# Expert rows gathered as each head is picked, with ten row slots and a third of the value rows summed on TensorE

## The diff under test

- The experts of a head are picked as soon as that head is ranked (`pick_step` works on one head). GpSimd waits for 16 experts at a time in place of 128. VectorE chooses two heads of the first tile before its first row; the other six are chosen between its u rows, one step after every fourth row. The second tile's heads are chosen between the first tile's v rows.
- The tokens are stored by rows after the first head's scores in place of after the eighth's.
- There are ten row slots in place of six; the four new ones lie in another buffer.
- Every third v row (j % 3 == 2, 42 of 128) is summed on TensorE: ScalarE writes a diagonal matrix of the row's weights (one per token), and TensorE multiplies it with the row and accumulates in two PSUM banks, which VectorE adds to its own sum at the end of the tile. GpSimd waits for the engine that read the slot last.

The core of the diff (the old `pick_step` body, the semaphores' declarations and small buffers are cut):

```diff
@@ -40,7 +40,8 @@
 NEG = -1.0e30
 PANEL = 256
 RING = 5
-ROWS = 6
+ROWS = 10
+DIAGS = 4
 BANKS = 4
+def on_tensor(j):
+
+    return j % 3 == 2
+
+
+def tensor_rows(t, j):
+
+    return t * sum(on_tensor(i) for i in range(128)) + sum(on_tensor(i) for i in range(j))
+
+
+def vector_rows(t, table, j):
+
+    v = 128 - tensor_rows(0, 128)
+    mine = j if table == 0 else sum(not on_tensor(i) for i in range(j))
+    return t * (128 + v) + table * 128 + mine
+
+
 def peer_tensor(pe, cnt, sem, k, l):
@@ -2131,7 +2149,28 @@
                                       start=True, stop=True)
             ins.then_inc(sem.act_bank_filled, 1)
             cnt.next("act_bank")
-    store_features_tensor(pe, cnt, sem, k, k.xn2)
+        if j == 1:
+            store_features_tensor(pe, cnt, sem, k, k.xn2)
+
+    for t in range(2):
+        banks = []
+        for half in range(2):
+            pe.wait_ge(sem.dve_bank_free, cnt["dve_bank"] + half + 1)
+            banks.append(k.bank["dve"][(cnt["dve_bank"] + half) % BANKS])
+        mine = [j for j in range(128) if on_tensor(j)]
+        for j in mine:
+            n = gather_count(l, t, 1, j)
+            slots = len(k.gather)
+            d = l * tensor_rows(2, 0) + tensor_rows(t, j)
+            pe.wait_ge(sem.diagonal_row_ready, d + 1)
+            pe.wait_ge(sem.row_gathered[n % slots], 16 * (n // slots + 1))
+            for half in range(2):
+                ins = pe.matmul(banks[half], k.diag[:, d % DIAGS, :], k.gather[n % slots][:, half * 512:half * 512 + 512],
+                                  start=(j == mine[0]), stop=(j == mine[-1]))
+            ins.then_inc(sem.row_used_tensor, 1)
+        pe.wait_ge(sem.row_used_tensor, l * tensor_rows(2, 0) + tensor_rows(t + 1, 0))
+        pe.nop().then_inc(sem.dve_bank_filled, 2)
+        cnt.next("dve_bank", 2)
 
     pe.wait_ge(sem.experts_summed, cnt.next("experts_summed"))
             act.wait_ge(sem.act_bank_free, BANKS + cnt["act_bank"])
             act.nop().then_inc(sem.head_scores_ready, 1)
             cnt.next("head_scores_ready given")
-    store_features_scalar(act, cnt, sem, k, k.zt)
-    act.nop().then_inc(sem.token_rows_ready, 1)
-    cnt.next("token_rows_ready given")
+        if j == 1:
+            store_features_scalar(act, cnt, sem, k, k.zt)
+            act.nop().then_inc(sem.token_rows_ready, 1)
+            cnt.next("token_rows_ready given")
     for t in range(2):
         act.wait_ge(sem.best_ready, cnt.next("best_ready"))
         act.activation(k.gate[:, t], k.gate[:, t], ACT.Exp).then_inc(sem.gate_exp_ready, 1)
@@ -2176,6 +2216,17 @@
         act.wait_ge(sem.dots_ready, cnt.next("dots_ready"))
         act.activation(k.hdot, k.hdot, ACT.Gelu).then_inc(sem.gelu_ready, 1)
         act.wait_ge(sem.gelu_ready, cnt.next("gelu_ready given"))
+        act.wait_ge(sem.row_weights_ready, cnt.next("row_weights_ready"))
+        for j in range(128):
+            if on_tensor(j):
+                d = l * tensor_rows(2, 0) + tensor_rows(t, j)
+                if d >= DIAGS:
+                    act.wait_ge(sem.row_used_tensor, d - DIAGS + 1)
+                act.activation(k.diag[:, d % DIAGS, :], k.ident, ACT.Copy, scale=k.hdot[:, j:j + 1]
+                               ).then_inc(sem.diagonal_row_ready, 1)
+        act.wait_ge(sem.diagonal_row_ready, l * tensor_rows(2, 0) + tensor_rows(t + 1, 0))
+        act.nop().then_inc(sem.row_weights_read, 1)
+        cnt.next("row_weights_read given")
 
 
 def top16(dve, cnt, sem, k, values, index, scores):
-def pick_step(dve, cnt, sem, k, l, t, step):
-
-    if step < 2:
...
+def pick_step(dve, cnt, sem, k, l, t, h):
+
+    flat = k.flat[:, h, :]
+    dve.tensor_scalar(k.rank[:, 0], flat, 4, None, ALU.logical_shift_right)
+    dve.tensor_scalar(k.rank[:, 1], flat, 15, None, ALU.bitwise_and).then_inc(sem.dve_done, 1)
+    dve.wait_ge(sem.dve_done, cnt.next("dve_done"))
+    dve.tensor_copy(k.rankf, k.rank).then_inc(sem.dve_done, 1)
+    dve.wait_ge(sem.dve_done, cnt.next("dve_done"))
+    iota = k.c2["iota16"].unsqueeze(1).to_broadcast([P, 32, 16])
+    rk = k.rankf.rearrange("p s k -> p (s k)").unsqueeze(2).to_broadcast([P, 32, 16])
+    dve.tensor_tensor(k.hot.rearrange("p s k c -> p (s k) c"), rk, iota, ALU.is_equal).then_inc(sem.dve_done, 1)
+    dve.wait_ge(sem.dve_done, cnt.next("dve_done"))
+    keys = k.tif[:, 2 * h:2 * h + 2, :].unsqueeze(2).to_broadcast([P, 2, 16, 16])
+    dve.tensor_tensor(k.hot, k.hot, keys, ALU.mult).then_inc(sem.dve_done, 1)
+    dve.wait_ge(sem.dve_done, cnt.next("dve_done"))
+    dve.tensor_reduce(k.key.rearrange("p s k -> p (s k)"), k.hot.rearrange("p s k c -> p (s k) c"), AX, ALU.add
+                      ).then_inc(sem.dve_done, 1)
+    dve.wait_ge(sem.dve_done, cnt.next("dve_done"))
     dve.scalar_tensor_tensor(k.key[:, 0, :], k.key[:, 0, :], float(NKEYS), k.key[:, 1, :], ALU.mult,
-                                      ALU.add).then_inc(sem.dve_done, 1)
-    dve.wait_ge(sem.dve_done, cnt.next("dve_done"))
-    dve.tensor_scalar(k.key[:, 0, :], k.key[:, 0, :], float(l * NKEYS * NKEYS), None, ALU.add).then_inc(sem.dve_done, 1)
-    dve.wait_ge(sem.dve_done, cnt.next("dve_done"))
-    dve.tensor_copy(k.expert[:, t, :], k.key[:, 0, :]).then_inc(sem.experts_ready, 1)
+                             ALU.add).then_inc(sem.dve_done, 1)
+    dve.wait_ge(sem.dve_done, cnt.next("dve_done"))
+    dve.tensor_scalar(k.expert[:, t, 16 * h:16 * h + 16], k.key[:, 0, :], float(l * NKEYS * NKEYS), None, ALU.add
+                      ).then_inc(sem.experts_ready, 1)
     dve.wait_ge(sem.experts_ready, cnt.next("experts_ready given"))
 
+
+def gate_start(dve, cnt, sem, k, t):
     best, gate = k.gmax, k.gate[:, t]
     dve.tensor_copy(best, gate[:, :, 0]).then_inc(sem.dve_done, 1)
     dve.wait_ge(sem.dve_done, cnt.next("dve_done"))
+def choose_step(dve, cnt, sem, k, l, t, step):
+
+    h, part = step // 4, step % 4
+    if part < 3:
+        rank_step(dve, cnt, sem, k, t, h, part)
+    else:
+        pick_step(dve, cnt, sem, k, l, t, h)
+
+
 def peer_vector(dve, cnt, sem, k, l):
 
-    for h in range(PEER_H):
+    slots = len(k.gather)
+    begun = 2
+    for h in range(begun):
         dve.wait_ge(sem.head_scores_ready, cnt.next("head_scores_ready"))
-        for step in range(3):
-            rank_step(dve, cnt, sem, k, 0, h, step)
-    for step in range(3):
-        pick_step(dve, cnt, sem, k, l, 0, step)
-    gate_step(dve, cnt, sem, k, 0)
+        for part in range(4):
+            choose_step(dve, cnt, sem, k, l, 0, 4 * h + part)
     dve.wait_ge(sem.token_rows_ready, cnt.next("token_rows_ready"))
-    slots = len(k.gather)
+    done = l * vector_rows(2, 0, 0)
     for t in range(2):
         for table in range(2):
             for j in range(128):
-                row_number = table * 128 + j
-                if t == 0 and row_number % 8 == 7:
-                    step = row_number // 8
-                    if step < 3 * PEER_H:
-                        rank_step(dve, cnt, sem, k, 1, step // 3, step % 3)
-                    elif step < 3 * PEER_H + 3:
-                        pick_step(dve, cnt, sem, k, l, 1, step - 3 * PEER_H)
-                    elif step == 3 * PEER_H + 3:
-                        gate_step(dve, cnt, sem, k, 1)
+                if table == t and j % 4 == 3:
+                    step = j // 4 + (4 * begun if t == 0 else 0)
+                    if t == 0 and step % 4 == 0 and step < 4 * PEER_H:
+                        dve.wait_ge(sem.head_scores_ready, cnt.next("head_scores_ready"))
+                    if t == 0 and step < 4 * PEER_H:
+                        choose_step(dve, cnt, sem, k, l, 0, step)
+                    elif t == 0 and step == 4 * PEER_H:
+                        gate_start(dve, cnt, sem, k, 0)
+                    elif t == 0 and step == 4 * PEER_H + 2:
+                        gate_step(dve, cnt, sem, k, 0)
+                if t == 0 and table == 1 and j % 4 == 3:
+                    choose_step(dve, cnt, sem, k, l, 1, j // 4)
+                if t == 1 and table == 0 and j == 7:
+                    gate_start(dve, cnt, sem, k, 1)
+                if t == 1 and table == 0 and j == 15:
+                    gate_step(dve, cnt, sem, k, 1)
+                if table == 1 and on_tensor(j):
+                    continue
                 n = gather_count(l, t, table, j)
+                if t == 1 and table == 0 and j == 0:
+                    dve.wait_ge(sem.row_weights_read, cnt.next("row_weights_read"))
                 dve.wait_ge(sem.row_gathered[n % slots], 16 * (n // slots + 1))
                 row = k.gather[n % slots]
                 if table == 0:
@@ -2292,17 +2357,25 @@
                 elif j == 0:
                     ins = dve.tensor_scalar(k.acc[:, t, :], row, k.hdot[:, j:j + 1], None, ALU.mult)
                 else:
-                    dve.wait_ge(sem.row_used, n)
+                    dve.wait_ge(sem.row_used, done + vector_rows(t, table, j))
```

(56 more changed lines are left out.)

## The program it belongs to

```python
def peer_ffn(z, wq, subkeys, u_tab, v_tab):       # B = 1, S = 256, D = 1024; 8 heads, K = 16
    zt = z.reshape(B * S // PEER_TOK_BLOCK, PEER_TOK_BLOCK, D)       # 2 tiles of 128 tokens
    def block(zb):
        q = (zb @ wq).reshape(PEER_TOK_BLOCK, Hp, 2, half)
        s = jnp.einsum('thpd,hpnd->thpn', q, subkeys).astype(jnp.float32)     # 128 keys each
        s_top, i_top = lax.top_k(s, K)
        cand = (s_top[:, :, 0, :, None] + s_top[:, :, 1, None, :]).reshape(PEER_TOK_BLOCK, Hp, K * K)
        score, flat = lax.top_k(cand, K)
        i1 = jnp.take_along_axis(i_top[:, :, 0], flat // K, axis=-1)
        i2 = jnp.take_along_axis(i_top[:, :, 1], flat % K, axis=-1)
        expert = i1 * PEER_NKEYS + i2
        gate = jax.nn.softmax(score, axis=-1)
        h = jnp.einsum('thkd,td->thk', u_tab[expert], zb).astype(jnp.float32)
        act = (gate * jax.nn.gelu(h, approximate=False)).astype(zb.dtype)
        return jnp.einsum('thk,thkd->td', act, v_tab[expert])
    return lax.map(block, zt).reshape(B, S, D)

def second_block(x, ...):
    for l in range(DEPTH):                        # DEPTH = 2
        ...
        x = x + merged @ w_out[l]
        x = x + peer_ffn(rmsnorm(x, ln2_w[l]), peer_wq[l], peer_subkeys[l], peer_u[l], peer_v[l])
    return rmsnorm(x, lnf_w)
```

## Baseline

| What | Before |
|---|---|
| Median of 3 runs | 4759.2 us (4756.39 to 4781.94) |
| Span of the profiled execution | 4781.6 us (it is the slowest of the 3 runs, 4781.94 us) |
| TensorE busy | 2737.0 us (57%) |
| VectorE busy | 2547.2 us (53%) |
| ScalarE busy | 581.8 us (12%) |
| GpSimd busy | 1275.6 us (27%) |
| Software DMA queue (the row gathers) | 538.77 MB, 31.3% of the 16 engines' span |
| Gathers issued (line 2327) | 1024, 512 for each layer |
| First gather of the first layer | 2419.6 us from the start |

### Profiler output for the unedited kernel

The page is one execution under the profiler, slowest core; times in us unless marked ns, Lnnn a source line. Parts: engine busy times, 40 slices in busy tenths (PEclk is TensorE's granted clock), DMA queues, the critical chain, the costliest instruction groups (busy, mean ns, idle before and its releaser), DMA issues.

```text
span 4781.6 us, 33533 instructions
## 1 busy us (share of the span) xinstructions
PE 2737.0 (57%) x12124; PEld 1911.1 (40%) x12124; DVE 2547.2 (53%) x4561; ACT 581.8 (12%) x1325; POOL 1275.6 (27%) x1081
## 2 busy tenths in 40 slices
PE   8998899998879978978900000007897970000000
PEld 3445444344568867857800000006885760000000
DVE  0126423301263234335488988884334468898887
ACT  1133011101301011015100000001103410000000
POOL 0001000000010000000067777770000007767775
PEclk9999999999979988989955555558988995555555
DMA  8223222122114431231569889992223228889997
GB/s 270 70 80 122 85 66 79 61 80 71 55 44 141 141 97 62 60 92 54 159 236 323 316 283 361 366 356 82 80 54 94 93 71 307 317 306 335 359 350 282
DMA packets 422891, 819.68 MB, mean 171 GB/s; under 512 B 25487, under 2 KB 288837, under 8 KB 422470
## 3 DMA queue, kind: packets, MB, share of 16 engines
q0 software_dynamic: 147744, 538.77, 31.3%
q1 hardware_dynamic: 268238, 271.75, 18.2%
q10 hardware_dynamic: 6744, 7.01, 0.5%
HBM read 816.37 MB, written 1.07 MB: 171 GB/s over the span
## 4 chain that ended last, share of the span: by engine, by line
PE 54%; POOL 17%; DVE 15%; issue 6%; DMA 5%; ACT 3%; SPq 0%; DVEq 0%; ACTq 0%; POOLq 0%
POOL main L2327 17%; PE bank L1145 10%; PE bank L1296 8%; PE bank L472 6%; PE bank L1225 5%; DVE main L2296 4%; PE bank L1458 4%; DMA main<-in_peer_u,ints 3%; PE bank L391 3%; PE bank L2115 2%; PE bank L1111 2%; PE bank L2041 2%; PE bank L1724 1%; DMA main<-in_peer_v,ints 1%; PE bank L2061 1%
## 5 line engine op out<-in xcount | busy, mean ns | idle before, releaser
L2327 POOL DMA_INDIRECT main<-in_peer_u,ints x512 | 620.3, 1212 | 1939.5 <-DVE ints L2242 1764.8
L2143 PE MATMUL bank<-tables,main 128*128 128x128 f32 x32 | 7.4, 424 | 1678.8 <-DVEq L2306 1678.8
L2296 DVE SCALAR_TENSOR_TENSOR main<-main,scratch 128x1024 f32<-128x1024 f32 x508 | 652.4, 1284 | 86.1 <-DMA main<-in_peer_v,ints 42.9
L2290 DVE CUSTOM_DVE_ANT_0 main<-main 128x1024 f32<-128x1024 f32 x512 | 619.7, 1225 | 118.9 <-DMA main<-in_peer_u,ints 109.3
L2143 PEld LDWEIGHTS bank<-tables,main 128*128 128x128 f32 x32 | 6.6, 227 | 1679.2 <-DVEq L2306 1679.2
L2327 POOL DMA_INDIRECT main<-in_peer_v,ints x512 | 609.2, 1190 | 208.4 <-issue 148.2
L1145 PE MATMUL bank<-main,ring 128*128 128x512 f32 (+1 forms) x1408 | 459.3, 489 | 11.1 <-ACT main L456 11.1
L1296 PE MATMUL bank<-xreg,ring 128*128 128x256 f32 (+1 forms) x1760 | 404.3, 388 | 6.8 <-DVE xreg L1266 6.8
L1296 PEld LDWEIGHTS bank<-xreg,ring 128*128 128x128 f32 (+1 forms) x1760 | 334.8, 193 | 58.7 <-issue 10.8
L1145 PEld LDWEIGHTS bank<-main,ring 128*128 128x128 f32 x1408 | 270.1, 192 | 200.3 <-issue 180.2
L985 POOL DMA_DIRECT2D main<-in_masks x2 | 1.3, 672 | 1216.8 <-DVEq L907 1216.8
(11 more groups left out here) (384 smaller groups left out, 4104.8 us busy)
## 6 DMA issues: line engine op xcount, KB each, us to landing
ring<-in_w_in SPq DMA_DIRECT2D x78, 1024.0 KB, 5.1
ring<-in_w_ada SPq DMA_DIRECT2D x48, 1024.0 KB, 5.2
ring<-in_w_up SPq DMA_DIRECT2D x44, 1024.0 KB, 5.1
ring<-in_w_out SPq DMA_DIRECT2D x16, 1024.0 KB, 5.1
ring<-in_w_down SPq DMA_DIRECT2D x16, 1024.0 KB, 5.1
ring<-in_peer_wq SPq DMA_DIRECT2D x16, 1024.0 KB, 5.5
ring<-in_nsa_ck_w SPq DMA_DIRECT2D x16, 512.0 KB, 6.0
ring<-in_nsa_cv_w SPq DMA_DIRECT2D x16, 512.0 KB, 7.0
```

The source lines that it names most:

```text
L2290: ins = dve.tensor_tensor_reduce(row, row, k.zt[:, t, :], 1.0, 0.0, ALU.mult, ALU.add, k.hdot[:, j:j + 1])
L2296: ins = dve.scalar_tensor_tensor(k.acc[:, t, :], row, k.hdot[:, j:j + 1], k.acc[:, t, :], ALU.mult, ALU.add)
L2327: pool.indirect_dma_start(k.gather[n % slots], None, rows, bass.IndirectOffsetOnAxis(ap=k.expert[:, t, j:j + 1], axis=0)).then_inc(sem.row ...
```

## A guess before measuring

Transfers were taken as the bound late in the gather stage, with VectorE adding to that in the first tile; 67 - 16 + 50 - 9 = 92 us a layer, 184 for both, gave 4759 - 184 = 4575 us, range 4505 to 4645.

## Measured

Run time went down by 4.7%.

| | Before | After |
|---|---|---|
| Median | 4767.0 us (4756.4 to 4781.9, 4 runs) | 4537.4 us (4529.3 to 4574.8, 4 runs) |
| Ratio to before | | 0.9532, 95% interval 0.949 to 0.9575 |
| Span of the profiled execution | 4781.6 us | 4542.1 us |
| TensorE / VectorE / GpSimd busy | 2737.0 / 2547.2 / 1275.6 us | 3142.5 / 2349.1 / 1221.7 us |

The account below looks back on a forecast made before the run.

Parts of the forecast that it names:

- An earlier start with a price in the first u pass: Each layer's first gather leaves near 2352, 67 us earlier; the first tile's u rows take 222 against 206, costing 16 us.
- The first tile's v rows in 182 us: First tile, v rows: VectorE's 86 sums (110) plus eight heads (72) equal the transfers' 182 us, giving back 50 a layer.
- 8 us held back: First tile, v rows: an allowance of 8 us for collisions, leaving a gain of 50 us against today's 240 or so.
- The second tile bound by transfers, with nothing to gain: Second token tile: bound by transfers before and after, so taking 42 sums off VectorE there gives nothing.
- two levers here that should do nothing: Second tile: taking 42 sums off VectorE gives nothing; ten slots help only to bridge stalls.
- Ten slots only bridge stalls: Row slots of the gathers: having ten helps only to bridge stalls; no gain in us was given.
- TensorE keeps up: V rows on TensorE: 1.7 us a row, 3.5 at half clock, with 4.26 us between its rows.
- The way to a slower kernel: V passes: TensorE at half clock, diagonal loads unhidden, 5.6 us a row; 241 us a pass, 4811 in all; slower 0.04.
- 9 us a layer for bank additions, the GELU stall and weight panels: Each layer: two bank additions, the GELU stall and 9 weight panels sharing the DMA cost some 9 us.

## Looking back

### Why the prediction was right in its direction and fell short

**The main cause.** (A pass is the 128 gathers of one table, u or v, for one tile of 128 tokens.) In the first tile VectorE was the bound, and taking a third of its sums away shortened that tile's v pass; for the whole kernel this paid in full only with slots enough to let a row wait for TensorE. The four kernels that pick and gather head by head, with six or ten slots and with or without rows on TensorE, took 0.9916 (six slots, none on TensorE), 0.9798 (ten slots, none), 0.9847 (six slots, a third) and 0.9532 (ten slots, a third) of the time before. Alone, the slots are worth 1.2% and TensorE 0.7%; together they are worth 3.8%, or about 180 of the 223 us. With head by head and ten slots the first tile's v pass took 234 us; with TensorE's rows as well it took 182. With six slots, TensorE's rows shortened that pass from 241.7 to 208.5 us but lengthened the second tile's from 186.2 to 206.8. Picking head by head and starting early gave 0.8% by itself. That it pays more beside the other two was not tried with the old picking put back; with all eight heads of the first tile chosen before its first row the changed kernel took 4591.4 us, about 41 us more by the ratios.

**An earlier start with a price in the first u pass: right, and the price smaller than said.** The forecast had the first gather leave 67 us earlier in each layer, and 16 us of that lost in the first u pass. It left 66.4 us earlier in the first layer, and the u pass grew by 7.1 us there and by 5.8 us in the second layer. With head by head alone, six slots and nothing on TensorE, both of the first tile's passes became about 19 us longer each in the first layer, and the kernel gained only 0.8%. The full change gets its early start without that loss in the v pass.

**The first tile's v rows in 182 us: right, with one of its two reasons wrong.** The sum was 86 rows of 1.28 us and eight heads of 9 us, equal to 128 transfers of 1.42 us. The measured passes are 182.4 and 181.2 us. In the first, VectorE waited 0.5 us for rows of that pass, so that it was the bound as said. What filled the same time beside it was not transfers but GpSimd: 141.2 us of gathers and about 39 us of gaps of 0.30 us between them. What the pass had taken before was put at about 240 us. The pace that the forecast read from the trace, 1.61 us a gather, gives 206, and the passes had taken 222.9 and 213.7 us. So the forecast gain of 50 us (after 8 us held back) was 40.5 and 32.5.

**The second tile bound by transfers, with nothing to gain: wrong. This is the step that failed.** It took a DMA share of 98% and 1.42 us a gather, read over 100 us, for a bound of the transfers, so that neither fewer sums on VectorE nor more slots could help there. (The two passes had run at 1.45 and 1.48 us a gather on average.) Yet the second tile's two passes together became 19.4 and 17.7 us shorter, about 37 us for both layers, 36 of them in the v passes. A share of 97 to 100% stood beside 358, 382 and 384 GB/s in the v pass of the first layer (before, after, and with ten slots and every sum on VectorE), and in a kernel that kept VectorE's sum of the v rows in two PSUM banks the engines moved 408 GB/s at a share of 1.03: a share near 100% did not mean that no more would pass. What set the pace was GpSimd, which issues the gathers one by one. The group of the gathers in the second tile's v pass of the first layer, before the change (count, busy us, mean ns, idle us):

```profile
L2327 POOL DMA_INDIRECT main<-in_peer_v,ints x128 | 149.0, 1164 | 40.4 <-issue 38.4 <-DVE main L2293 1.1 <-DVE main L2296 1.0
```

A gather took 1.16 us and the next began 0.30 us after it, which makes up the pass of 188.1 us; GpSimd waited for a free slot for 2.1 us. At its shortest a gather takes 0.94 us, 1.24 with the gap. It takes longer when it is issued while VectorE is in the midst of an instruction that reads two inputs from SBUF. With the sum in PSUM, so that each of VectorE's sums reads only one input from SBUF, the gather fell to 0.94 us and the pace to 1.27 us. That edit also moved the sum's output out of SBUF, and the runs do not tell the two apart.

The forecast had two levers here that should do nothing, and both did something. With every sum on VectorE, ten slots in place of six brought the second tile's v passes from 186.2 and 187.7 us to 175.8 and 177.1, and the mean gather in the first of them from 1.15 to 1.08 us. With a third of the rows on TensorE as well they took 173.0 and 165.4. The first step is mostly GpSimd's gathers becoming shorter, not fewer waits for slots; why more slots shorten them was not followed.

**Ten slots only bridge stalls: wrong.** With six slots the change took 4705.8 us, against 4537.4 with ten and 4545.5 with eight. A TensorE row keeps its slot for some 6.2 us until its product starts and up to 3.75 us of products, 9.9 to 10.2 us. Divided by six slots this is 1.65 to 1.70 us a gather (the mean of the second tile's v passes was 1.61 to 1.63), divided by eight it is 1.24 to 1.28, about the issue pace of GpSimd. The forecast compared TensorE's 3.5 us a row with the 4.26 us between its rows, which says that it keeps up but not how long a slot is held.

**TensorE keeps up: right.** In the second tile's v pass of the first layer it was busy 98.9 of 173.1 us, at a granted clock of 0.83 on average, and GpSimd waited for it for 3.7 us in the whole kernel. The way to a slower kernel that the forecast named, 5.6 us a row, did not come about.

**The total is closer than its terms.** The 37 us of the second tile are about the size of the miss, but the other terms missed too, in both directions: the price of the first u pass was 9 to 10 us a layer smaller than said, the gain of the first v pass 10 and 18 us smaller, and 9 us a layer for bank additions, the GELU stall and weight panels were never measured by themselves. That these largely cancel is luck.

The last gather of the first layer and the first of the second were 718.9 us apart before and 645.0 us after. Of these 73.9 us, some 66 are the early start, as in the first layer; the other 7.5 us were not followed.

### What to carry to other kernels

Count how long a buffer is held, from the issue of its load to the end of its reader, and divide by the number of buffers: an engine that is fast enough by its own busy time can still slow everything if it holds buffers long, and work moved to it and the buffers that it needs are one change (here 0.7% and 1.2% apart, 3.8% together). A DMA share near 100% at 360 GB/s is no proof of a bound; look at whether the issuing engine is waiting, and whether its own instructions have become longer than their shortest. An early start pays in full only if the engine that is the bound behind it has room.

### What the runs showed of the hardware

An indirect gather of 128 rows of 4 KB took GpSimd 0.93 to 0.97 us in these traces when VectorE was idle, but longer when it was issued while VectorE was in an instruction with two inputs in SBUF. The timeline of the kernel before, at its first gathers (the short read-outs of the dots left out):

```profile
2423.42 0.94 POOL L2327 DMA_INDIRECT main<-in_peer_u,ints  x1 [0.30 <-issue]
...
2426.22 1.23 DVE L2290 CUSTOM_DVE_ANT_0 main<-main 128x1024 f32<-128x1024 f32 x1 [1.03 <-DMA main<-in_peer_u,ints]
2426.30 1.96 POOL L2327 DMA_INDIRECT main<-in_peer_u,ints  x1 [0.30 <-issue]
...
2428.16 1.23 DVE L2290 CUSTOM_DVE_ANT_0 main<-main 128x1024 f32<-128x1024 f32 x1 [0.71 <-DMA main<-in_peer_u,ints]
2428.57 1.64 POOL L2327 DMA_INDIRECT main<-in_peer_u,ints  x1 [0.30 <-issue]
...
2429.41 1.23 DVE L2290 CUSTOM_DVE_ANT_0 main<-main 128x1024 f32<-128x1024 f32 x1
2430.51 0.95 POOL L2327 DMA_INDIRECT main<-in_peer_u,ints  x1 [0.30 <-issue]
...
2430.67 1.23 DVE L2290 CUSTOM_DVE_ANT_0 main<-main 128x1024 f32<-128x1024 f32 x1
```

The gather at 2426.30, just behind the start of a dot, takes 1.96 us, and the one at 2428.57 takes 1.64: both end 0.81 to 0.82 us after the dot. The one at 2430.51 is issued when its dot has only 0.13 us left and takes 0.95 us. An instruction with one large input can do it too: the first sum of a tile, a `tensor_scalar` of 128x1024 from SBUF to SBUF, made the gather issued in it last 1.32 us. By the Trainium skill, "SBUF — State Buffer", section "Who interferes with whom", a VectorE instruction with two inputs in SBUF contends with a GpSimd instruction that reads SBUF, and the one that is issued second waits. The gather reads its row numbers from SBUF, and for a gather issued behind a dot the trace agrees: 1.96 us just behind its start, 0.95 us near its end. For a dot issued behind a gather it shows no wait: the one at 2430.67, 0.16 us after a gather began, took its usual 1.23 us.

One core read rows from HBM at 408 GB/s over a pass of 161 us, against 358 GB/s in that pass before. The same page of the Trainium skill, section "A bandwidth-pool intuition that's wrong (but worth ruling out)", puts the path from HBM to a core at about 358 GB/s, as half of what one stack gives, for two cores. Here, with one core at work, the measurement is higher than that share, and it decides.
